# Where VectorE makes its low halves during the top-k, and what the first key product waits for

### Which function is being tuned?

```python
q  = (xb @ w_q).reshape(p, 8, 2, 128)
sc = jnp.einsum('thpc,hpnc->thpn', q, sub_keys)          # 128 keys per half
s1, i1 = lax.top_k(sc[:, :, 0], 16); s2, i2 = lax.top_k(sc[:, :, 1], 16)
cand = s1[..., :, None] + s2[..., None, :]
top_s, sel = lax.top_k(cand.reshape(p, 8, 256), 16)
eidx = take(i1 * 128 + i2, sel); gate = softmax(top_s)
act = gelu(einsum('td,ted->te', xb, u[eidx])) * gate
out = einsum('te,ted->td', act, v[eidx])                 # 16384 experts
```

### What does the change do?

The low halves stand at other places of the selection: one ahead of the second token block's first search, two in its second search, and so on; 15 instead of 13 of the 16 stand inside the top-k, and the rest follow the gates as before. The first product waits for all eight copies of queries in place of the eighth copy of scores, and its second pair of halves waits for the same.

```diff
                 if f == 0:
                     if first and e < 2:
-                        if e == 0:
-                            pe.wait_ge(sc_out, 8)
+                        pe.wait_ge(q_out, PH)
...
                 for t in range(NT):
                     dve.wait_ge(sc_out, 4 * t + 4)
                     us = range(16 * t, 16 * t + 16)
+                    if t:
+                        few_lows(1)
                     for u in us:
                         ins = dve.max(VAL[:, u, 0:8], SC[:, u, :])
-                        if t and u % 16 == 7:
-                            few_lows(1)
                     link(ins)
                     for u in us:
...
-                        if t and u % 16 == 7:
+                        if t and u % 16 in (2, 11):
                             few_lows(1)
                     link(ins)
-                    if t:
-                        few_lows(1)
                     for u in us:
                         ins = dve.max(VAL[:, u, 8:16], SC2[:, u % 16, :])
                     link(ins)
-                    if t == 0:
-                        few_lows(1)
+                    few_lows(1)
                     for u in us:
                         ins = dve.max_index(IDX[:, u, 8:16].bitcast(U32), VAL[:, u, 8:16], SC2[:, u % 16, :])
-                        if t and u % 16 == 3:
-                            few_lows(1)
                     link(ins)
                 dve.sem_inc(stage1_done, 1)
+                few_lows(1)
...
-                few_lows(1)
                 for u in range(16):
                     ins = dve.max(TOPV[:, u, 0:8], CAND[:, u, :])
+                    if u == 7:
+                        few_lows(1)
                 for u in range(16):
...
-                    if u == 7:
+                    if u == 9:
                         few_lows(1)
...
-                few_lows(1)
                 for u in range(16):
                     ins = dve.max_index(POS[:, u, 8:16].bitcast(U32), TOPV[:, u, 8:16], CAND2[:, u, :])
+                    if u == 3:
+                        few_lows(1)
                 link(ins)
-                few_lows(1)
...
-                    if i == 9:              # loop over rows, 16 steps
+                    if i in (1, 8):
                         few_lows(1)
...
-                    if i in (6, 14):        # loop over columns, 16 steps
+                    if i in (2, 9):
                         few_lows(1)
                 all_but(0)
+                few_lows(1)
```

### Where does the old version spend its time?

How to read it: one execution, slowest core, us unless ns; L and a number is a source line. 1 busy time by engine, 2 the same in 40 slices (tenths; PEclk the granted TensorE clock), 3 DMA queues, 4 the chain that set the end, 5 groups by cost and what they waited for, 6 DMA issues and landing times.

```text
span 2054.5 us, 47159 instructions
## 1 busy us (share of the span) xinstructions
PE 2011.0 (98%) x15668; PEld 1827.8 (89%) x15668; DVE 1414.5 (69%) x3066; ACT 1334.9 (65%) x3148; POOL 394.7 (19%) x348
## 2 busy tenths in 40 slices
PE   8999999999999999999999999999999999999998
PEld 8996999999999888888889959999999998888886
DVE  6863589588887666666668534985888876666666
ACT  6730556899999555555567315669999985555555
POOL 0331066422222000000004300764222220000000
PEclk9999999999999999999999999999999999999999
DMA  6412444444444555555553124454444445555554
GB/s 240 139 52 83 167 157 167 157 167 158 158 161 163 188 199 186 201 185 198 191 194 129 44 98 170 152 172 165 163 157 157 160 162 192 195 187 200 186 199 156
DMA packets 47027, 336.73 MB, mean 164 GB/s; under 512 B 5472, under 2 KB 5600, under 8 KB 6752
## 3 DMA queue, kind: packets, MB, share of 16 engines
q1 hardware_dynamic: 46944, 335.61, 47.6%
HBM read 334.54 MB, written 1.05 MB: 163 GB/s over the span
## 4 chain that ended last, share of the span: by engine, by line
PE 86%; DVE 9%; ACT 3%; DMA 1%; issue 1%; SPq 0%; ACTq 0%; DVEq 0%; PEldq 0%
PE ps L872 11%; PE ps L873 11%; PE ps L874 11%; PE ps L842 10%; PE ps L844 10%; PE ps L843 10%; PE ps L425 3%; PE ps L426 3%; PE ps L427 3%; PE ps L764 2%; PE ps L852 1%; PE ps L853 1%; DVE expert_lo L1829 1%; PE ps L441 1%; PE ps L443 1%; PE ps L442 1%
## 5 line engine op out<-in xcount | busy, mean ns | idle before, releaser
L842 PE MATMUL ps<-h_t_hi,expert_hi 128*128 128x256 f32 x2048 | 591.3, 289 | 12.3 <-DVE expert_lo L1829 8.5
L843 PE MATMUL ps<-h_t_lo,expert_hi 128*128 128x256 f32 x2048 | 578.5, 282 | 0.0
L844 PE MATMUL ps<-h_t_hi,expert_lo 128*128 128x256 f32 x2048 | 578.3, 282 | 0.0
L2029 POOL TENSOR_TENSOR expert_lo<-w_ring,expert_hi 128x512 fp32r<-128x512 f32 x204 | 289.8, 1428 | 719.2 <-ACT expert_hi L1064 717.7
L842 PEld LDWEIGHTS ps<-h_t_hi,expert_hi 128*128 128x128 f32 x2048 | 391.6, 191 | 15.6 <-ACT big L1069 8.2
L872 PE MATMUL ps<-expert_hi,act_hi 128*128 128x512 f32 x1008 | 392.2, 389 | 0.0
L873 PE MATMUL ps<-expert_lo,act_hi 128*128 128x512 f32 x1008 | 392.1, 389 | 0.0
L874 PE MATMUL ps<-expert_hi,act_lo 128*128 128x512 f32 x1008 | 392.1, 389 | 0.0
L843 PEld LDWEIGHTS ps<-h_t_lo,expert_hi 128*128 128x128 f32 x2048 | 392.0, 191 | 0.0
L844 PEld LDWEIGHTS ps<-h_t_hi,expert_lo 128*128 128x128 f32 x2048 | 391.6, 191 | 0.0
L1064 ACT CAST expert_hi<-w_ring 128x512 fp32r<-128x512 f32 x512 | 308.4, 614 | 98.0 <-PE ps L844 84.8
(11 more groups left out here) (319 smaller groups left out, 3113.9 us busy)
## 6 DMA issues: line engine op xcount, KB each, us to landing
w_ring<-u_t SPq DMA_DIRECT2D x128, 1024.0 KB, 4.9
w_ring<-v_t SPq DMA_DIRECT2D x128, 1024.0 KB, 4.9
w_ring<-w_in SPq DMA_DIRECT2D x30, 1024.0 KB, 5.0
w_ring<-w_q SPq DMA_DIRECT2D x16, 1024.0 KB, 4.9
w_ring<-w_out SPq DMA_DIRECT2D x8, 1024.0 KB, 4.8
big<-xconst SPq DMA_DIRECT2D x2, 1666.0 KB, 9.8
big<-keys SPq DMA_DIRECT2D x2, 1024.0 KB, 4.8
big<-rows SPq DMA_DIRECT2D x2, 576.0 KB, 11.9
```

The source lines that it names most:

```text
L842: pe.matmul(o, w_hi[:, c, :], HTH[:, d, :], start=d == 0, stop=False)
L843: pe.matmul(o, w_hi[:, c, :], HTL[:, d, :], start=False, stop=False)
L844: mm = pe.matmul(o, w_lo[:, c, :], HTH[:, d, :], start=False, stop=d == DC - 1)
L2029: pool.tensor_tensor(EL[:, m % 4, :], RING[:, m // 4, (m % 4) * 512:(m % 4 + 1) * 512], EH[:, m % 4, :].bitcast(F32), ALU.subtract).then_i ...
```

### How fast was the old version?

| | before |
|---|---|
| time, median of 3 | 2056.13 us (2056.11 to 2060.21) |
| profiled execution, its own time | 2056.85 us |
| its span | 2054.5 us |
| TensorE matmul busy | 2011.0 us (98%) |
| weight load busy | 1827.8 us (89%) |
| VectorE / ScalarE / GpSimd busy | 69% / 65% / 19% |
| granted clock | 0.998 |

### Faster or slower?

Faster: a run takes 0.51% less time than it did.

The changed kernel takes 2045.76 us (median of five, 2045.58 to 2047.11) against 2056.14 us (2056.11 to 2060.21) in the same session: 10.38 us less, a ratio of 0.9949 with a 95% interval of 0.9938 to 0.996. The profiled execution took 2047.11 us, its span is 2045.2 us.

A forecast was written before the change was run, and what follows sets the result against it. TensorE was taken to bound the kernel, held up by VectorE's low halves during the top-k. Idle terms of 10.5 and 2.4 us, less 2.4 us, gave a 10.5 us gain: 2045.6 us, between 2042.0 and 2052.0 us.

The forecast's parts named there:

- the end of the selection moves into slack: VectorE's selection in the top-k: it ends later relative to its own work by two subtractions, about 1.4 us, absorbed by slack.
- 10.5 us of idle time behind low halves: TensorE ahead of the u product: idle time behind VectorE's low halves, 10.5 us over both layers, counted as removable.
- 2.4 us behind the copied scores: TensorE ahead of the u product: idle time behind the copied scores, 2.4 us over both layers, counted as removable.
- The 2.4 us taken off: Deduction of 2.4 us: GpSimd's first low halves may catch the earlier start, and some low halves may still be late.
- the two idle terms: TensorE's idle time ahead of the u product: 10.5 us behind low halves plus 2.4 us behind copied scores, at most 12.9 us.
- The walk of the new order: VectorE's selection at the same durations: one low half every 5.5 to 6 us, each before TensorE needs it.
- The other side: VectorE's selection: low halves reached before their high halves, some 3 us a layer lost, 2062 us; chance of slower 0.05.

### Why was the prediction right?

**The main cause.** TensorE's product during the top-k was paced by VectorE's program order. The selection and the low halves fill VectorE almost wholly (48.92 of 50 us after the change, 49.13 before), but only the low halves are urgent: their order decides, not their number. Setting them ahead of the long stretches of the selection took away 3.4 us of TensorE's waiting in each layer (0.56, 1.25 and 1.55 us in the first), and with the places right the earlier first product added 1.4 us a layer. The new places with the old wait took 2048.56 us and both together 2045.76 us, against 2056.14 us before.

**What removes nothing can still win.** The prediction said that VectorE's work stays the same and that the end of the selection moves into slack. It did: behind the selection VectorE still waits up to 3.85 us for ScalarE's high halves.

**The size.** The prediction added 10.5 us of idle time behind low halves and 2.4 us behind the copied scores, took off 2.4 us, and came to 10.5 us; measured were 10.38 us. The mechanism was right, but that the sum fits so closely is luck: its terms were off and their errors cancel. Of the 10.5 us, 3.7 us were not to be had: they lie behind the selection (waits near 384 and 388 us in the first layer), they are the same 3.7 us after the change, and 2.0 us of them are weight loads counted beside the matmuls. The 2.4 us taken off were argued from GpSimd's first low halves and from late ones within the selection; neither showed as a wait of TensorE's matmuls. So the two idle terms gave 9.2 us. The other 1.2 us are what a stop costs TensorE beyond the idle time in its row: behind the stop at 336.43 us the first matmul took 0.38 us and the next began 0.22 us after it, where elsewhere they take 0.28 us and begin every 0.12 us. By the starts of the matmuls in the first layer, the first product came 1.46 us earlier, with 1.21 us in its idle row, and the three waits inside the selection gave 3.72 us, with 3.36 us in theirs. The idle row behind ScalarE ahead of the same product, which fell from 9.6 to 3.8 us, is no gain beside these: what fell are weight loads that stood still at the same stops.

**The walk of the new order.** The prediction expected a low half every 5.5 to 6 us, each before TensorE needs it. They came 4.6 to 7.5 us apart: it had taken the eight candidate additions at 2.32 us, and they took 4.70 us. The low halves ahead of them ended up to 2.7 us early, and that lead paid for the slow additions; the seventh to twelfth ended only 0.13 to 0.15 us before their products began. The new order holds TensorE's pace, but in that part with nothing to spare.

**The other side.** The prediction's slow case was that VectorE would reach a high half too early and stand still, about 2062 us. VectorE did so for 0.34 and 0.52 us in the first layer, which cost nothing that the traces show. There is a slow case of that size, but by another way: with the new wait and the old places the kernel took 2063.59 us, because a low half behind the slowed additions left TensorE idle for 3.9 us in each layer, and the granted clock fell to the 1.2 GHz level with it. The prediction treated the earlier start as a term that adds; alone it costs 7 us.

### What carries over to other kernels?

When an engine does urgent small work between the steps of a long task in program order, write down what stands ahead of each urgent piece and what it costs at its slowest, not at its mean, and put the urgent piece ahead of the stretch that varies. Before an idle row is counted as a gain, see when its waits occur, since those of another stage on the same line stay, and whether it counts matmuls and weight loads both. An earlier start can be worth nothing while a later step sets the pace, and it can shift the phases of engines that slow each other; here it made the kernel 7 us slower until that step was mended.

### What did the runs show of the hardware?

- The eight additions on VectorE that build the candidates of the top-k took between 1.34 and 4.70 us from run to run and layer to layer. A single one took 0.18 to 0.43 us, or 1.26 to 1.50 us, and in eight traces each of the 34 long ones ended 0.05 to 0.28 us behind the end of a subtraction of GpSimd. Searches kept their time (8 in 0.99 and 0.98 us beside GpSimd's work in the changed kernel), but with the changed kernel's sixth low half put back behind these additions, a copy of 128x256 took 1.35 us in the second layer where it took 0.28 elsewhere.
- That a shared port is the reason is the account of the Trainium skill, "SBUF — State Buffer", section "SBUF: two separate sides"; the ends measured here agree with it, and no run took GpSimd's work away.
- TensorE's clock fell within the kernel, not only at its beginning. Each of the six waits of 3.36 to 3.93 us that low halves caused during the top-k went with a stretch at a granted clock of 0.50; the six of 1.54 to 1.69 us did not, and two of 1.73 and 1.75 us, each the second long wait of its layer, did. What decides between these is not shown. A wait that goes with such a fall costs more than its length: 4.7 us for one of 3.46 us.
- The clock also fell, or did not, between the two layers, where the runs leave the kernel as it was. With a granted clock of 1.00 from 1030 to 1060 us that section took 602.8 to 603.2 us in four profiled executions, with 0.94 it took 604.3 to 604.4 us in three, and with 0.89 it took 605.8 us in that of the changed kernel. So profiled spans that differ by 1 or 2 us are better compared layer by layer.
- With the new places behind the first stage, the executions of a kernel lay close together: within 1.1 to 2.9 us, in four or five executions each of three kernels. With the sixth low half alone put back behind the additions, ten executions ran from 2047.68 to 2061.96 us, and 19 of the kernel before from 2054.45 to 2065.95 us. The counts differ, so that this steadiness comes with the places is likely, not shown.
